# A mixture-of-experts loop whose steps are put in another order on every engine

## The chip, the cores and the metric

The kernel runs on one core of one Trainium2 chip. The metric is the device time of one launch in microseconds. Engines are named as the profile names them: PE is TensorE's products and PEld its weight loads, DVE is VectorE, ACT is ScalarE, POOL is GpSimd, SP is SyncE, which only issues transfers here.

## What is computed

Two layers of a decoder trunk, each a mixer followed by a mixture of experts. The change touches the mixture of experts alone. Each of 1,024 tokens goes to two of 16 experts:

```python
def expert_block(args):
    xc, e = args
    return (jax.nn.silu(xc @ w_gate[e]) * (xc @ w_up[e])) @ w_down[e]
```

`w_gate` and `w_up` are 1024 x 512, `w_down` 512 x 1024, all float32. The tokens of an expert are padded to chunks of rows; the result is weighted and added to the residual by a later phase.

## The kernel before

`moe_phase` routes the tokens, and then loops over the 16 experts, and in each over its chunks of 128 rows (one to four here; 23 chunks in the first layer, 24 in the second). In the code `j` counts chunks over all experts, and `e` is the expert.

**Split products.** TensorE multiplies a reduced float32 format. Each float32 operand is split into a high part, a cast, and a low part, the operand minus its high part. A product is three passes: high by low, low by high, high by high. The row's parts are `xhi`, `xlo` and `ahi`, `alo` (of the hidden rows); the weight's parts are `whi`, `wlo`. In the profile these are `x_high`, `hidden_low`, `w_high` and so on. Products name the weight first: `ps<-w_low,x_high` is the high part of the rows times the low part of the weight. Lines 195 to 197 are the three passes.

**Pieces.** An expert's weights are six pieces of 1 MiB: piece 0 and 2 the two halves of gate, 1 and 3 those of up, 4 and 5 those of down. SP loads them into four places (`w_raw`; piece 4 follows piece 1, and piece 5 piece 2, in the same place), so a load waits until the low part of the piece before it in that place has been taken. ScalarE makes the high part (`split_hi`, line 772, "cast"), VectorE the low part (`split_lo`, line 826), except of piece 0, which is GpSimd's (`first_lo`, line 690).

**A chunk.** GpSimd gathers its 128 rows (`gather`, lines 677 and 680). TensorE transposes them (`transpose_rows`, line 710). ScalarE and VectorE apply scale and shift to one half each (`h_part`, lines 777 and 831), ScalarE casts (`x_hi`, 783), VectorE subtracts (`x_lo`, 836). TensorE makes four hidden products (`hidden`, pieces 0 to 3). ScalarE takes SiLU of a gate half (787), VectorE multiplies by the up half (`gated`, 841), TensorE transposes the half (`transpose_hidden`, 726), ScalarE casts it (`a_hi`, 791), VectorE subtracts (`a_lo`, 846). TensorE makes the down product (`down`, pieces 4 and 5, two halves of columns). ScalarE and VectorE copy the two column halves (813, 866), and GpSimd stores the rows (697).

**Order.** Each engine has a program of its own, written out by hand, and waits for the others by semaphores. Within an engine nothing is overtaken. The order of calls in each `body` is thus what the change is about. `first(...)` runs its steps only in an expert's first chunk, `ahead(...)` only in its last chunk, and then for the next expert; otherwise both take a branch and add to a semaphore instead. GpSimd's two queues of work, descriptor writing for gathers and stores and the low part of piece 0, are one program too.

## Time and profile before

| | |
|---|---|
| median of 3 runs | 3123.18 us (3120.71 to 3125.25) |
| the profiled execution | 3121.95 us, span 3120.3 us |
| TensorE products | 2535.2 us busy, 81% of the span |
| VectorE | 1786.3 us, 57% |
| ScalarE | 1148.3 us, 37% |
| GpSimd | 940.0 us, 30% |
| mean granted TensorE clock | 0.905 of full speed |

Busy times are sums over the span; products overlap, so a busy TensorE is not one at its peak. The two expert loops lie at about 860 to 1350 us and 2546 to 3065 us of the span. The page's chain of work that ended last covers only the end of the program, so the loops are read from the waits and from the timeline.

### The profile page before, as it was taken

How to read it: one execution, taken by the hardware profiler on the slowest of the kernel's cores; microseconds unless marked ns; L12 is line 12 of the kernel's file. 1: busy time of each engine (PE TensorE's matmuls, PEld its weight loads, DVE VectorE, ACT ScalarE, POOL GpSimd, SP SyncE). 2: the span in 40 equal slices, each digit the busy share in tenths (PEclk: the TensorE clock that was granted, in tenths of full speed). 3: DMA queues.
4: the chain of work that ended last, by engine and by line, in shares of the span. 5: the costliest groups of instructions: out<-in, count | busy, mean ns of one | idle time of the engine just before them, and what ended most of it. 6: DMA issues, size and time to landing. Idle time of an engine off the chain costs nothing. (4 is left out here: it accounts for less than half of the span.)

```text
span 3120.3 us, 39719 instructions
## 1 busy us (share of the span) xinstructions
PE 2535.2 (81%) x13702; PEld 2037.7 (65%) x13703; DVE 1786.3 (57%) x1935; ACT 1148.3 (37%) x1532; POOL 940.0 (30%) x736
## 2 busy tenths in 40 slices
PE   2599838889489889946899999998998959988872
PEld 1479725658378788835776676685685549887762
DVE  6488765536575666563337437437436553557676
ACT  0421133341354555543223223224123433555663
POOL 0132049964032222230025107107105101232333
PEclk8799969999699999975898998999998879999996
DMA  9411003351475676551222222313203143558776
GB/s 396 154 41 42 13 31 105 122 182 34 165 274 207 245 266 249 208 216 56 70 85 78 88 85 84 81 51 120 86 28 121 48 170 134 212 192 308 268 288 224
DMA packets 121385, 454.46 MB, mean 146 GB/s; under 512 B 11824, under 2 KB 45104, under 8 KB 93648
## 3 DMA queue, kind: packets, MB, share of 16 engines
q1 hardware_dynamic: 102416, 376.73, 33.8%
q0 software_dynamic: 18880, 76.55, 6.8%
q8 instruction: 55, 0.90, 0.1%
q14 instruction: 34, 0.28, 0.0%
HBM read 395.96 MB, written 65.67 MB: 148 GB/s over the span
## 5 line engine op out<-in xcount | busy, mean ns | idle before, releaser
L195 PE MATMUL ps<-w_low,x_high 128*128 128x256 f32 x1504 | 436.5, 290 | 19.4 <-DVE x_low L836 18.7
L196 PE MATMUL ps<-w_high,x_low 128*128 128x256 f32 x1504 | 426.4, 283 | 0.0
L197 PE MATMUL ps<-w_high,x_high 128*128 128x256 f32 x1504 | 426.2, 283 | 0.0
L826 DVE TENSOR_TENSOR w_low<-w_raw,w_high 128x2048 fp32r<-128x2048 f32 x160 | 408.3, 2578 | 26.5 <-ACT w_high L772 25.1
L772 ACT CAST w_high<-w_raw 128x2048 fp32r<-128x2048 f32 x184 | 347.9, 1907 | 126.3 <-DMA w_raw<-in_experts 125.3
L2088 POOL TENSOR_SCALAR work<-work,small 128x256 f32<-128x256 f32 x128 | 162.9, 1273 | 578.4 <-DMA work<-acs_rows 332.4
L195 PEld LDWEIGHTS ps<-w_low,x_high 128*128 128x128 f32 x1504 | 289.2, 192 | 37.6 <-issue 33.0
L196 PEld LDWEIGHTS ps<-w_high,x_low 128*128 128x128 f32 x1504 | 289.4, 192 | 0.3
L197 PEld LDWEIGHTS ps<-w_high,x_high 128*128 128x128 f32 x1504 | 289.0, 192 | 0.0
L195 PE MATMUL ps<-ssm_h_low,piece_high 128*128 128x512 f32 x640 | 255.4, 399 | 20.0 <-DVE piece_low L2195 20.0
L196 PE MATMUL ps<-ssm_h_high,piece_low 128*128 128x512 f32 x640 | 252.0, 394 | 0.0
L197 PE MATMUL ps<-ssm_h_high,piece_high 128*128 128x512 f32 x640 | 251.9, 394 | 0.0
L2017 PE MATMUL ps<-work 128*128 128x512 f32 x512 | 235.2, 619 | 0.8 <-ACT work L2158 0.8
L195 PE MATMUL ps<-w_low,hidden_high 128*128 128x512 f32 x376 | 161.3, 429 | 72.5 <-DVE hidden_low L846 72.4
L690 POOL TENSOR_TENSOR w_low<-w_raw,w_high 128x2048 fp32r<-128x2048 f32 x30 | 143.9, 4798 | 214.9 <-ACT w_high L772 214.9
L1115 DVE SCALAR_TENSOR_TENSOR work<-work,mix x120 | 192.2, 1602 | 21.7 <-DVE work L1115 21.0
L2017 PEld LDWEIGHTS ps<-work 128*128 128x128 f32 x512 | 101.2, 200 | 123.7 <-issue 122.3
L697 POOL DMA_DIRECT2D yrows<-work x47 | 27.0, 575 | 491.0 <-DVE work L866 346.3
L195 PEld LDWEIGHTS ps<-ssm_h_low,piece_high 128*128 128x128 f32 x640 | 121.7, 190 | 47.4 <-DVE piece_low L2195 22.9
L197 PE MATMUL ps<-w_high,hidden_high 128*128 128x512 f32 x376 | 151.5, 403 | 0.0
L841 DVE TENSOR_TENSOR work<-ps,work 128x256 f32<-128x256 f32 x94 | 39.7, 422 | 194.6 <-ACT work L787 97.5
L196 PE MATMUL ps<-w_high,hidden_low 128*128 128x512 f32 x376 | 150.9, 401 | 0.0
(408 smaller groups left out, 5593.7 us busy)
## 6 DMA issues: line engine op xcount, KB each, us to landing
w_raw<-in_experts SPq DMA_DIRECT2D x192, 1024.0 KB, 6.3
work<-in_ada_w SPq DMA_DIRECT2D x6, 4096.0 KB, 18.7
work<-in_ada_w SPq DMA_DIRECT2D x96, 256.0 KB, 2.8
yrows<-work POOLq DMA_DIRECT2D x47, 512.0 KB, 3.0
work<-acs_rows SPq DMA_DIRECT2D x32, 512.0 KB, 7.8
work<-in_ssm_xbc SPq DMA_DIRECT2D x24, 512.0 KB, 3.4
work<-x_parked SPq DMA_DIRECT2D x24, 512.0 KB, 3.3
x_parked<-work SPq DMA_DIRECT2D x24, 512.0 KB, 2.6
```

The costliest lines, as they stand in the source:

```text
L195: nc.tensor.matmul(out_, lh, rl, start=start, stop=False)
L196: nc.tensor.matmul(out_, ll, rh, start=False, stop=False)
L197: return nc.tensor.matmul(out_, lh, rh, start=False, stop=stop)
L690: nc.gpsimd.tensor_tensor(wlo[:, 0], raw[:, 0], whi[:, 0].bitcast(f32), ALU.subtract).then_inc(lo_pool, 1)
L697: pool.dma_start(yrows[bass.ds(j * P, P), :], ysb).then_inc(y_stored, 16)
L772: nc.scalar.copy(whi[:, q], raw[:, slot[q]]).then_inc(hi_first if q == 0 else hi_last if q == 5 else hi_done, 1)
L826: nc.vector.tensor_tensor(wlo[:, q], raw[:, slot[q]], whi[:, q].bitcast(f32), ALU.subtract).then_inc(lo_done, 1)
L841: nc.vector.tensor_tensor(a_[:, h], ps[:, 2 * h + 1, 0:FH], sg_[:, h], ALU.mult).then_inc(a_ready, 1)
L1115: st.link(nc.vector.scalar_tensor_tensor(y, u, w, y, ALU.mult, ALU.add))
L2017: last = nc.tensor.matmul(ps[:, 6 + h], gT[a][:, k], ow[:, k, h * HALF:(h + 1) * HALF], start=(k == 0), stop=(k == GT - 1))
L2088: nc.gpsimd.tensor_scalar(mt[b][:, hh, 0:CHUNK], rbc[:, hd], acg[:, c * TPC, hd:hd + 1], 0.0, ALU.subtract, ALU.min)
```

## The change

All of it is in the loops of `moe_phase`; the arithmetic, the tiles and the loads stay. GpSimd gathers the rows of the chunk after next before it takes the low part of piece 0 and stores. TensorE makes each hidden product as eight products of one kind, then eight of the next (high by high, low by high, high by low), and each half of down likewise over both halves of columns; it transposes the next chunk's rows ahead of the product of piece 3. ScalarE's cast of piece 4 moves from the chunk before behind the first SiLU of the chunk that uses it, and `h_part` ahead of the next expert's cast of piece 0. VectorE's low parts of pieces 3 (and 4) stand in the expert's first chunk, `h_part` ahead of `a_lo` of the second half, and the next expert's low part of piece 1 ahead of the copy of the result. GpSimd has one low part, that of piece 0, as before.

```diff
@@ -690,13 +690,13 @@
                         nc.gpsimd.tensor_tensor(wlo[:, 0], raw[:, 0], whi[:, 0].bitcast(f32), ALU.subtract).then_inc(lo_pool, 1)
 
                     def body(e, j, first, ahead):
+                        pool.wait_ge(turned, j + 2)
+                        gather(j + 2)
                         ahead(lambda: first_lo(e + 1))
                         pool.wait_ge(y_act, j + 2)
                         pool.wait_ge(y_dve, j + 2)
                         pool.sem_inc(rows_seen, 1)
                         pool.dma_start(yrows[bass.ds(j * P, P), :], ysb).then_inc(y_stored, 16)
-                        pool.wait_ge(turned, j + 2)
-                        gather(j + 2)
                         pool.wait_ge(y_stored, j * 16 + 16)
                         pool.sem_inc(y_free, 1)
 
@@ -710,15 +710,32 @@
                             last = nc.tensor.transpose(ps[:, k // 4, (k % 4) * P:(k % 4 + 1) * P], xg[:, k * P:(k + 1) * P], ident)
                         last.then_inc(turned, 1)
 
-                    def hidden(j, e, q, done, ks=range(KD)):
-
-                        if ks[0] == 0:
-                            wait_lo(pe, e, q)
-                        for k in ks:
-                            w = slice(k * FH, (k + 1) * FH)
-                            last = three_passes(ps[:, q, 0:FH], xhi[:, k], xlo[:, k], whi[:, q, w], wlo[:, q, w], k == 0, k == KD - 1)
-                        if ks[-1] == KD - 1:
-                            last.then_inc(done, 1)
+                    def wait_hi(e, q):
+
+                        if q == 0:
+                            pe.wait_ge(hi_first, e + 1)
+                        elif q == 5:
+                            pe.wait_ge(hi_last, e + 1)
+                        else:
+                            pe.wait_ge(hi_done, e * 4 + q)
+
+                    def hidden_highs(e, q):
+
+                        wait_hi(e, q)
+                        for k in range(KD):
+                            nc.tensor.matmul(ps[:, q, 0:FH], xhi[:, k], whi[:, q, k * FH:(k + 1) * FH], start=(k == 0), stop=False)
+
+                    def hidden_low_x(q):
+
+                        for k in range(KD):
+                            nc.tensor.matmul(ps[:, q, 0:FH], xlo[:, k], whi[:, q, k * FH:(k + 1) * FH], start=False, stop=False)
+
+                    def hidden_low_w(e, q, done):
+
+                        wait_lo(pe, e, q)
+                        for k in range(KD):
+                            last = nc.tensor.matmul(ps[:, q, 0:FH], xhi[:, k], wlo[:, q, k * FH:(k + 1) * FH], start=False, stop=(k == KD - 1))
+                        last.then_inc(done, 1)
 
                     def transpose_hidden(j, h):
                         pe.wait_ge(a_ready, j * 2 + h + 1)
@@ -726,36 +743,48 @@
                             last = nc.tensor.transpose(ps[:, 4 + h, f * P:(f + 1) * P], a_[:, h, f * P:(f + 1) * P], ident)
                         last.then_inc(ta[h], 1)
 
-                    def down(e, h, col):
-
-                        for f in range(2):
-                            w = slice(f * D + col * HALF, f * D + (col + 1) * HALF)
-                            last = three_passes(ps[:, 6 + col], ahi[:, 2 * h + f], alo[:, 2 * h + f], whi[:, 4 + h, w], wlo[:, 4 + h, w],
-                                         h == 0 and f == 0, h == 1 and f == 1)
+                    def down(h, a, w, first=False, end=False):
+
+                        for col in range(2):
+                            for f in range(2):
+                                n_ = slice(f * D + col * HALF, f * D + (col + 1) * HALF)
+                                last = nc.tensor.matmul(ps[:, 6 + col], a[:, 2 * h + f], w[:, 4 + h, n_], start=(first and f == 0), stop=(end and f == 1))
                         return last
 
                     transpose_rows(0)
 
                     def body(e, j, first, ahead):
+                        pe.wait_ge(xhi_ready, j + 1)
+                        hidden_highs(e, 0)
                         pe.wait_ge(xlo_ready, j + 1)
-                        hidden(j, e, 0, gd[0])
-                        hidden(j, e, 1, ud[0])
-                        hidden(j, e, 2, gd[1])
-                        hidden(j, e, 3, ud[1], range(KD // 2))
+                        hidden_low_x(0)
+                        hidden_low_w(e, 0, gd[0])
+                        for q, done in ((1, ud[0]), (2, gd[1])):
+                            hidden_highs(e, q)
+                            hidden_low_x(q)
+                            hidden_low_w(e, q, done)
                         transpose_hidden(j, 0)
-                        hidden(j, e, 3, ud[1], range(KD // 2, KD))
-                        pe.wait_ge(alo_ready, j * 2 + 1)
-                        wait_lo(pe, e, 4)
+                        transpose_rows(j + 1)
+                        hidden_highs(e, 3)
+                        hidden_low_x(3)
+                        hidden_low_w(e, 3, ud[1])
+                        pe.wait_ge(ahi_ready, j * 2 + 1)
+                        wait_hi(e, 4)
                         pe.wait_ge(y_act, j + 1)
                         pe.wait_ge(y_dve, j + 1)
-                        down(e, 0, 0)
+                        down(0, ahi, whi, first=True)
+                        pe.wait_ge(alo_ready, j * 2 + 1)
+                        down(0, alo, whi)
                         transpose_hidden(j, 1)
-                        transpose_rows(j + 1)
-                        down(e, 0, 1)
+                        wait_lo(pe, e, 4)
+                        down(0, ahi, wlo)
+                        pe.wait_ge(ahi_ready, j * 2 + 2)
+                        wait_hi(e, 5)
+                        down(1, ahi, whi)
                         pe.wait_ge(alo_ready, j * 2 + 2)
+                        down(1, alo, whi)
                         wait_lo(pe, e, 5)
-                        down(e, 1, 0)
-                        down(e, 1, 1).then_inc(d_done, 1)
+                        down(1, ahi, wlo, end=True).then_inc(d_done, 1)
 
                     chunks(pe, body)
 
@@ -796,22 +825,22 @@
                     act.sem_inc(y_free, 1)
                     h_part(0)
                     x_hi(0)
-                    split_hi(0, 4, None)
 
                     def body(e, j, first, ahead):
                         silu(j, 0)
+                        first(lambda: split_hi(e, 4, None))
+                        a_hi(j, 0)
                         silu(j, 1)
+                        h_part(j + 1)
                         ahead(lambda: split_hi(e + 1, 0, j + 1))
-                        a_hi(j, 0)
                         first(lambda: split_hi(e, 5, None))
                         a_hi(j, 1)
-                        h_part(j + 1)
                         x_hi(j + 1)
                         ahead(lambda: split_hi(e + 1, 1, j + 1))
                         act.wait_ge(d_done, j + 1)
                         act.wait_ge(y_free, j + 1)
                         nc.scalar.copy(ysb[:, 0:HALF], ps[:, 6]).then_inc(y_act, 1)
-                        ahead(lambda: [split_hi(e + 1, q, j + 1) for q in (2, 3, 4)])
+                        ahead(lambda: [split_hi(e + 1, q, j + 1) for q in (2, 3)])
 
                     chunks(act, body)
 
@@ -850,21 +879,21 @@
                     split_lo(0, 2)
                     h_part(0)
                     x_lo(0)
-                    split_lo(0, 3)
 
                     def body(e, j, first, ahead):
                         gated(j, 0)
-                        first(lambda: split_lo(e, 4))
+                        first(lambda: [split_lo(e, 3), split_lo(e, 4)])
                         a_lo(j, 0)
                         gated(j, 1)
+                        h_part(j + 1)
+                        a_lo(j, 1)
                         first(lambda: split_lo(e, 5))
-                        a_lo(j, 1)
-                        h_part(j + 1)
                         x_lo(j + 1)
+                        ahead(lambda: split_lo(e + 1, 1))
                         dve.wait_ge(d_done, j + 1)
                         dve.wait_ge(y_free, j + 1)
                         nc.vector.tensor_copy(ysb[:, HALF:D], ps[:, 7]).then_inc(y_dve, 1)
-                        ahead(lambda: [split_lo(e + 1, q) for q in (1, 2, 3)])
+                        ahead(lambda: split_lo(e + 1, 2))
 
                     chunks(dve, body)
```

ScalarE, at the end of an expert's last chunk and the beginning of the next expert. Rows are instructions in program order with their line, here of the kernel before: the copy of the result, and, in a branch, three casts, of pieces 2, 3 and 4.

```order
L813 COPY work<-ps 128x512
L627 COMPARE_AND_BRANCH
L627 UNCONDITIONAL_BRANCH
L769 ISA
L772 CAST w_high_6024<-w_raw_6023 128x2048
L769 ISA
L772 CAST w_high_6024<-w_raw_6023 128x2048
L769 ISA
L772 CAST w_high_6024<-w_raw_6023 128x2048
L629 UNCONDITIONAL_BRANCH
```

The same engine in the changed kernel, from the first SiLU of a chunk on: piece 4's cast, in a branch, then `a_hi`, the second SiLU and `h_part`.

```order
L816 ACTIVATE work<-ps 128x256
L627 COMPARE_AND_BRANCH
L627 UNCONDITIONAL_BRANCH
L798 ISA
L801 CAST w_high_6024<-w_raw_6023 128x2048
L629 UNCONDITIONAL_BRANCH
L820 CAST hidden_high_6192<-ps 128x256
L816 ACTIVATE work<-ps 128x256
L804 REGISTER_ALU
L806 ACTIVATE x_gathered_6194<-ps,modc 128x128 x4
```

The third cast has left the end of the expert and stands behind the next chunk's first SiLU; before, two SiLUs followed each other behind it.

TensorE in the middle of the down product, in the kernel before: the second hidden half is transposed, then the next chunk's rows, and the three passes follow each other product by product (`hidden_high` and `hidden_low` are the hidden rows' parts).

```order
L726 MATMUL ps<-cst,work 128x128 x2
L708 ISA
L710 MATMUL ps<-cst,work 128x128 x8
L195 MATMUL ps<-w_low_6025,hidden_high_6192 128x512
L196 MATMUL ps<-w_high_6024,hidden_low_6193 128x512
L197 MATMUL ps<-w_high_6024,hidden_high_6192 128x512
```

The same in the changed kernel, from the first pass of the down product to the end of the chunk.

```order
L751 MATMUL ps<-w_high_6024,hidden_high_6192 128x512 x4
L751 MATMUL ps<-w_high_6024,hidden_low_6193 128x512 x4
L741 REGISTER_ALU
L743 MATMUL ps<-cst,work 128x128 x2
L649 REGISTER_ALU
L751 MATMUL ps<-w_low_6025,hidden_high_6192 128x512 x4
L751 MATMUL ps<-w_high_6024,hidden_high_6192 128x512 x4
L751 MATMUL ps<-w_high_6024,hidden_low_6193 128x512 x4
L649 REGISTER_ALU
L751 MATMUL ps<-w_low_6025,hidden_high_6192 128x512 x4
```

The products that read the low part of piece 5 were four of the last twelve, the first of them the first; now they are the last four of the chunk. The eight transposes of rows (line 710) have left this place and stand ahead of piece 3.

## Rows read from the trace of the kernel before

**Rows 1.** The page, first part: busy us, share and instructions of each engine

```profile
PE 2535.2 (81%) x13702; PEld 2037.7 (65%) x13703; DVE 1786.3 (57%) x1935; ACT 1148.3 (37%) x1532; POOL 940.0 (30%) x736
```

**Rows 2.** Stretches: length, busy us of PE, PEld, DVE, ACT, POOL, clock, DMA share, GB/s

```profile
2546.39:2762.07 215.68, 208.21 (x1452) 191.12 (x1453) 92.50 (x127) 88.36 (x131) 41.28 (x34) 0.99 0.43 155
2567.14:2604.11 36.97, 36.97 (x264) 34.40 (x265) 9.74 (x20) 8.71 (x19) 3.52 (x6) 1.00 0.16 58
2897.86:3044.60 146.74, 120.49 (x794) 106.96 (x793) 111.15 (x90) 92.26 (x97) 50.86 (x24) 0.97 0.80 297
```

**Rows 3.** Waits in layer 1's loop: who waited for whom, us in total, times, longest

```profile
PEld ps L195 <- DVE w_low L826: 45.2, 32, 2.8
PE ps L195 <- DVE hidden_low L846: 38.4, 31, 2.4
PEld ps L726 <- DVE work L841: 13.4, 15, 1.8
```

**Rows 4.** Timeline of TensorE: start, us, instruction, idle time ahead and its end

```profile
1137.45 0.28 PE L197 MATMUL ps<-w_high,x_high 128*128 128x256 f32 x1
...
1138.17 0.28 PE L197 MATMUL ps<-w_high,x_high 128*128 128x256 f32 x1
...
1158.95 0.38 PE L195 MATMUL ps<-w_low,x_high 128*128 128x256 f32 x1 [0.67 <-DVE x_low L836]
...
1181.68 0.39 PE L195 MATMUL ps<-w_low,hidden_high 128*128 128x512 f32 x1
...
1182.14 0.39 PE L197 MATMUL ps<-w_high,hidden_high 128*128 128x512 f32 x1
...
1183.18 0.38 PE L195 MATMUL ps<-w_low,x_high 128*128 128x256 f32 x1 [0.66 <-DVE x_low L836]
```

**Rows 5.** Timeline of ScalarE in the chunk from 1158.95

```profile
1167.60 1.90 ACT L772 CAST w_high<-w_raw 128x2048 fp32r<-128x2048 f32 x1 [4.15 <-DMA w_raw<-in_experts]
1169.41 0.65 ACT L787 ACTIVATE work<-ps 128x256 f32<-128x256 f32 x2
1169.94 1.90 ACT L772 CAST w_high<-w_raw 128x2048 fp32r<-128x2048 f32 x1
...
1175.76 1.50 ACT L777 ACTIVATE x_gathered<-ps,modc 128x128 f32<-128x128 f32 x4 [0.50 <-PE ps L710]
1180.74 1.05 ACT L783 CAST x_high<-x_gathered 128x1024 fp32r<-128x1024 f32 x1 [3.47 <-DVE x_gathered L831]
```

**Rows 6.** Timeline of VectorE in the same chunk

```profile
1170.16 2.28 DVE L826 TENSOR_TENSOR w_low<-w_raw,w_high 128x2048 fp32r<-128x2048 f32 x1
...
1173.95 5.08 DVE L826 TENSOR_TENSOR w_low<-w_raw,w_high 128x2048 fp32r<-128x2048 f32 x1 [0.85 <-ACT w_high L772]
1178.96 0.41 DVE L846 TENSOR_TENSOR hidden_low<-ps,hidden_high 128x256 fp32r<-128x256 f32 x1
...
1181.82 1.23 DVE L836 TENSOR_TENSOR x_low<-x_gathered,x_high 128x1024 fp32r<-128x1024 f32 x1 [1.18 <-ACT x_high L783]
```

**Rows 7.** Timeline of GpSimd in this chunk and the two before it

```profile
1118.51 0.20 POOL L677 COPY small<-small 128x1 uint32 x1
1119.54 0.99 POOL L680 DMA_INDIRECT work<-hrows,small  x1 [0.83 <-POOL small L677]
1127.72 4.58 POOL L690 TENSOR_TENSOR w_low<-w_raw,w_high 128x2048 fp32r<-128x2048 f32 x1 [7.19 <-ACT w_high L772]
...
1137.60 0.80 POOL L677 COPY small<-small 128x1 uint32 x1
1139.23 2.20 POOL L680 DMA_INDIRECT work<-hrows,small  x1 [0.83 <-POOL small L677]
...
1171.93 4.95 POOL L690 TENSOR_TENSOR w_low<-w_raw,w_high 128x2048 fp32r<-128x2048 f32 x1 [7.10 <-ACT w_high L772]
```

**Rows 8.** The loads of weight pieces in layer 1's loop (line 660): issue to landing

```profile
DMA to landing us min/median/max: 4.7/6.3/8.8
```

**Rows 9.** A stretch behind a wait, columns as in rows 2

```profile
2918.40:2921.80 3.40, 3.40 (x10) 2.62 (x9) 1.93 (x4) 2.60 (x2) 0.00 (x0) 0.51 0.88 306
```

## The prediction

> **What bounds the kernel now.** I read the page first. TensorE is the busiest engine, at 81% of the span, but its two expert loops are only about 1,000 us of 3,120 [rows 1], and the change touches these alone. So I went to stretches of the loops. In a run of 36.97 us in which TensorE works through two chunks that neither start nor end an expert, it is busy in all of it: 18.5 us a chunk [rows 2]. In six experts of one chunk each, one behind the other, a chunk takes 146.74 / 6 = 24.5 us, with 120.5 us of TensorE busy and the DMA engines at 0.80 [rows 2]. The difference, 6 us, is lost only where an expert's weights are split in the same chunk that uses them. Counted on TensorE's timeline, the 47 chunks of both layers are 17 of these "singles" with another expert behind them (mean 24.2 us), 12 pairs of an expert's first and last chunk, 3 chunks between such a pair, the two last experts and layer 0's first. A pair: 215.68 us hold four pairs and three chunks between [rows 2], (215.68 - 3 x 18.5) / 4 = 40.1; layer 0's pairs give the same mean.
>
> The list of waits says what holds TensorE: VectorE's low part of a weight piece, the low part of the hidden rows, and the product of SiLU and up [rows 3]. A single that starts at 1158.95 and is followed at 1183.18 [rows 4] shows the places. ScalarE casts piece 4 as soon as it has landed, after 4.15 us of waiting, and the two SiLUs stand behind it at 1169.41 [rows 5]: TensorE waits for the first half's hidden rows, up to 1.8 us and 13.4 us in layer 1 [rows 3]. VectorE's low part of piece 5 then takes 5.08 us instead of 2.28, because GpSimd's low part of the next expert's piece 0 (lo0) runs from 1171.93 to 1176.88: VectorE starts at 1173.95 and ends 2.15 us after GpSimd does [rows 6, 7]. Behind it stand a_lo (1178.96), VectorE's half of h_part, then ScalarE's x_hi, which waits 3.47 us (1180.74), and x_lo (1181.82) [rows 5, 6]. All half of TensorE's down product of 12 products, and the next chunk, come after that.
>
> **TensorE's own work** does not change: products of 256 columns follow each other every 0.12 us (six steps in 0.72), those of 512 every 0.23 [rows 4]. A piece's hidden product is 24 x 0.12 = 2.87 us, one pass over one half of down 4 x 0.23 = 0.91 us. A chunk without a wait is 18.25 us: the 18.5 above less a wait of about 0.25 for the hidden rows' low part.
>
> **The changed single, step by step**, from the chunk's first product (t = 0). TensorE: piece 0 done at 2.9, piece 1 at 5.75, piece 2 at 8.6, transposes until 9.7, piece 3 until 12.6, then six passes of 0.91 with the second hidden transpose among them, end at 18.25. The last pass is the only one that needs the low part of piece 5 (I call it lo5).
> I follow the work that goes round from one lo5 to the next:
> - lo5 ends; piece 2 of the next expert is issued 0.2 us later, and lands after 4.7 to 8.8 us, median 6.3 [rows 8]. It has few loads beside it then, so I take 4.9. Sum 5.1.
> - ScalarE: casts of pieces 2 and 3 (1.9 and 1.8), SiLU 0.3, cast of piece 4 (1.85), a_hi 0.4 (as many columns as a SiLU), SiLU 0.3, h_part 1.5, cast of the next expert's piece 0, 1.9 [rows 5]. Sum 15.1. The four casts are 1.9 each; that h_part is now ahead of the last one is what makes it end at about t = 14.0. In the kernel before it ended at 1171.84, t = 12.9.
> - GpSimd takes over 0.1 us later and needs 4.58 us [rows 7]; lo5 waits for it and ends 2.2 us later. Sum 22.0.
>
> So the period is **22.0 us** where it was 24.2, and lo5 ends at t = 20.9 against 20.1 before (1179.03). The gain comes from what stands behind lo5: before, 1179.03 to 1183.18 is 4.15 us; now it is one pass, 0.1 + 0.91, since x_hi and the first pass of the next chunk no longer need lo5, and x_lo (1.23 us behind lo5) is done before the second pass wants it. The wait for lo5 stays: TensorE would reach the last pass at about 17.9, with 0.6 for late casts, and waits 3.0 us. 17 x 2.2 = **37 us**.
> Bounds: with every landing at the median, the period is 23.4; at 18.25 TensorE would be the bound.
>
> **Pairs.** No GpSimd low part falls into a first chunk, so lo5 waits for its own cast. Counted the same way, piece 4 is issued when the chunk starts plus 3, lands at 8, its cast ends at 10, piece 3's and 4's low parts (2.2 each, moved into this chunk) at 12.3, a_lo at 12.7 against 13.5 when TensorE wants it; lo5 about 0.4 to 1.4 late. I take 19.0 (18.6 to 19.6) where a mean first chunk has 21.1 of the pair's 40.1. TensorE's wait for the SiLU behind piece 4's cast goes. The last chunk loses its 0.5 us wait for a_lo: 18.3 where it was 19.0. GpSimd's low part now blocks x_lo until t = 18, but TensorE begins with the high pass, and wants x_lo at 19.2. 40.1 - 37.3 = 2.8, times 12 = **33 us**. Bounds 2.2 to 3.3 a pair.
>
> **The rest.** Layer starts 1 us each (high pass ahead of x_lo), the last experts 0.7 each: **3 us**. Extra branches of ScalarE and VectorE (a skip each) 0 to 0.1 us a chunk, the nearest being turns of the loop that show no gap of TensorE; I take 2 us as a loss. The gather issued ahead of the store is 0.8 + 0.83 + 2.2 us of GpSimd [rows 7]: from t = 9.7 it ends at 13.5, just ahead of the cast that lo0 waits for, so it costs nothing by about 0.5 us; a later gather is paid in full. The store itself leaves later by nothing: it waits for y in both.
>
> **The clock.** After 7 of the 17 waits of 2.8 us the records show half speed, for 3.4 us each time (2918.4 to 2921.8 at 0.51) [rows 9]. After the new wait only one pass and the next chunk's first product can pay for that, 1.7 us, of which 0.5 is hidden by ScalarE's chain: 7 x 1.2 = **8 us** lost. The Trainium skill's "TensorE: Matmul & The Clock Gate", section "HAM oscillation — how this bites in real kernels", tells of loops in which the wait between bursts puts each burst at the lower clock. By that every single would pay, 17 x 1.2 = 20 us instead of 8, and the sum would be 51 us. The rows show 7 of 17, and the wait hardly grows, so the sum goes by 7.
>
> **Sum.** 37 + 33 + 3 - 2 - 8 = 63 us. The profiled execution took 3121.95 us (span 3120.3), 1.2 us under the median of the runs shown: 3121.95 - 63 = 3059, and **3060 us** on the median's side. A change under 0.2% (6 us) could not be told from none.
>
> **Rivals.**
> A, landings: the loads of a single are six of 1 MiB, with a gather and a store of half of one, in 22.0 us instead of 24.2. At 0.80 for 24.5 us that is a share of 0.89 [rows 2]; all engines busy, it would be 0.80 x 24.5 = 19.6 us. So the period is not set by the DMA engines, but landings may lengthen. Each 1 us on piece 2's landing is 17 us, and about 5 on pairs. Landings 1 to 2 us longer give 3080 to 3105. The Trainium skill's "DMA: Bandwidth & Descriptors", section "Bandwidth", has a core's transfers from HBM bound by about 358 GB/s. By it, as an estimate, 7.3 MB of a single need 20.5 us. That too is under 22.0, and changes what the fast rival can reach, not the sum.
> B, fast: landings short enough that GpSimd begins at the old 12.9; the singles take 20.2 to 21. 3030 to 3045.
> C, clock: half speed after each new wait, 12 us more than forecast: 3072, within my range.
> D, slower: GpSimd's low part is queued behind the wait for the transposes and the gather. Its index copy and its descriptor writing took 0.80 and 2.2 us where VectorE's low parts were running [rows 7], against 0.20 and 1.0 elsewhere, and now they meet the low parts of pieces 3 and 4, which were moved to the same place. Each 1 us that lo0 starts later is 17 us. From 3.7 us on (lo0 at t = 17.8 instead of 14.1) the 63 us are used up; at 5 us, the time is 3145. Against it: it would need the gather to take twice the 3.8 us of these rows.
> E, no change: the split is bound by slots (a piece's load waits for the low part of the piece that was there), and both loads and casts around it stay as late as now: singles at 24.2, only pairs gain, clock as now: 3122 - 34 = 3088. Only with D's half beside it is nothing left: 3117 to 3129.
>
> **How the numbers follow.** Forecast with C 58%, A 20%, B 10%, D 7%, E's nothing-left 5%. Predicted 3060; the range 3028 to 3103 takes in B and nearly all of A and leaves out the ends. Faster: 58 + 20 + 10 = 0.88; same 0.05; slower 0.07.
>
> **What would show it.** Chunks of singles at 22.0 us from first product to first product, pairs at 37.3, chunks between at 18.25. TensorE's waits for hidden rows' low part (38 us in layer 1 [rows 3]) under 5; a wait of about 3 us ahead of the last pass of 17 chunks, ended by VectorE's w_low; none for x_lo. ScalarE's cast of piece 4 with no SiLU behind it. GpSimd's w_low starting 14 us into a single. Wrong: ScalarE waiting for DMA by more than about 2 us ahead of piece 2 or piece 0, GpSimd's gather ending after t = 14.5, half speed in most singles, or a wait of TensorE ahead of the first high pass.

## The result and the profile after

The changed kernel takes **3103.51 us** (median of 6 runs, 3099.52 to 3109.14), the kernel before 3120.74 on the same chip (6 runs): a ratio of **0.9946 [0.9931, 0.996]**, 17 us faster. The forecast was 63 us; the time lies just above the range. The span of the profiled execution is 3100.8 us.

The page's first part and three stretches of layer 1's loop: four pairs with three chunks between, two such chunks, and the last five experts of one chunk (columns as in [rows 2]).

```profile
PE 2557.3 (82%) x13702; PEld 2073.9 (67%) x13703; DVE 1796.9 (58%) x1935; ACT 1141.7 (37%) x1532; POOL 907.0 (29%) x736
```

```profile
2532.00:2748.00 216.00, 213.93 (x1520) 199.75 (x1521) 106.18 (x133) 91.96 (x135) 40.65 (x37) 0.99 0.47 166
2571.70:2608.35 36.65, 36.65 (x266) 34.43 (x264) 10.67 (x20) 12.52 (x22) 8.09 (x7) 1.00 0.17 57
2900.80:3024.58 123.78, 107.19 (x661) 97.09 (x661) 89.55 (x76) 75.98 (x79) 37.22 (x20) 0.87 0.79 295
```

Two chunks between take 36.65 us, 18.3 each, as forecast. Five singles take 123.78, which is 24.8 each, no less than the 24.5 of [rows 2], and the clock has fallen from 0.97 to 0.87. Counted on TensorE's timeline over both layers, the means in us are:

| | before | forecast | after |
|---|---|---|---|
| 17 singles | 24.18 | 22.0 | **24.40** (23.5 to 25.3) |
| 12 pairs | 40.0 | 37.3 | **38.66** |
| first chunk of a pair | 21.06 | 19.0 | 20.34 (19.1 to 21.8) |
| last chunk of a pair | 18.96 | 18.3 | 18.32 |
| half speed in the loops, us | 20.5, 6 ends of singles | 7 ends of singles, as counted before | 99.0, 17 ends of singles |

The waits of TensorE in layer 1's loop (who waits for whom: us in total, times, longest; first products, then weight loads):

```profile
PE ps L751 <- DVE w_low L855: 29.7, 15, 3.0
PE ps L726 <- issue: 8.3, 9, 1.2
PE ps L726 <- ACT x_high L812: 2.8, 1, 2.8
PE ps L751 <- ACT hidden_high L820: 1.3, 2, 0.7
```

```profile
PEld ps L751 <- DVE w_low L855: 36.0, 15, 3.5
PEld ps L726 <- issue: 17.7, 15, 3.1
```

Two of the three waits of [rows 3] are gone, and that for `x_lo`: no row is left for the hidden rows' low part (38.4 us before) or for the product of SiLU and up. One wait of size is left, for piece 5's low part ahead of the last pass: 36.0 us on the weight loads, 45.2 for `w_low` in [rows 3]. Behind it stands a new one, "issue", ahead of the next chunk's first product.

A single behind a pair, from 2876.76 to 2900.80, shows where its time goes. GpSimd first:

```profile
2881.01 0.58 POOL L699 DMA_DIRECT2D yrows<-work  x1 [4.64 <-DVE work L895]
2888.75 0.98 POOL L677 COPY small<-small 128x1 uint32 x1 [7.17 <-issue]
2890.56 0.99 POOL L680 DMA_INDIRECT work<-hrows,small  x1 [0.82 <-POOL small L677]
2891.58 4.58 POOL L690 TENSOR_TENSOR w_low<-w_raw,w_high 128x2048 fp32r<-128x2048 f32 x1
```

The store of `y` is issued at 2881.01 and lands 5.7 us later; GpSimd waits for that landing (line 700, the end of its chunk). Before the change stores landed sooner. The 47 stores of both loops, before (line 697) and after (line 699):

```profile
DMA to landing us min/median/max: 2.9/3.0/3.4
```

```profile
DMA to landing us min/median/max: 2.9/5.8/8.3
```

In the 17 singles it was 3.0 to 3.4 us before, and is 5.3 to 7.7 now: at its issue two or three loads of 1 MiB are still under way, where one at most was before. After the landing GpSimd turns its expert loop, and the gather's index copy begins at 2888.75, 2.1 us after the landing, though the transposes it is queued behind had ended at 2886.74. The low part of piece 0 (lo0) begins when the gather's descriptors are written, 14.8 us into the chunk. Next VectorE and TensorE at the end of the same chunk:

```profile
2893.56 4.76 DVE L855 TENSOR_TENSOR w_low<-w_raw,w_high 128x2048 fp32r<-128x2048 f32 x1
2898.24 1.21 DVE L865 TENSOR_TENSOR x_low<-x_gathered,x_high 128x1024 fp32r<-128x1024 f32 x1
```

```profile
2894.26 1.07 PE L751 MATMUL ps<-w_high,hidden_low 128*128 128x512 f32 x4
2898.37 1.48 PE L751 MATMUL ps<-w_low,hidden_high 128*128 128x512 f32 x4 [3.04 <-DVE w_low L855]
2900.80 2.07 PE L726 MATMUL ps<-w_high,x_high 128*128 128x256 f32 x8 [0.96 <-issue]
```

TensorE waits 3.04 us for piece 5's low part (lo5), does the last pass, stands still for 0.96 us, and then makes eight products of 256 columns in 2.07 us, where they took 1.12 at full speed. The clock from the last pass on, in a stretch in which the DMA engines are at 0.98:

```profile
2899.10:2905.93 6.83, 5.87 (x26) 5.16 (x26) 3.92 (x4) 3.28 (x3) 0.58 (x1) 0.50 0.98 360
```

What TensorE does in the "issue" time of a later single is in the rows of its sequencer (line, operation and count: least, median and most ns, first and last start):

```profile
L634 PEldq TENSOR_LOAD <-small x1: 311/311/311, 2948.5 to 2948.5; - x1
L634 PEldq FUSED_REGOPS  x1: 151/151/151, 2948.8 to 2948.8; - x1
...
L635 PEldq TENSOR_LOAD <-small x1: 307/307/307, 2949.2 to 2949.2; - x1
```

These are the two register loads with which an expert begins (how many chunks, and which is its first). The sequencer stands at the wait for lo5 until 2947.7, turns both loops until 2950.1, 2.4 us, and only then issues the next chunk. Four products, 1.2 us together, lie beside it.

The chunk after that turn shows the loads (ScalarE):

```profile
2952.60 3.71 ACT L801 CAST w_high<-w_raw 128x2048 fp32r<-128x2048 f32 x2 [3.04 <-DMA w_raw<-in_experts]
2956.22 0.37 ACT L816 ACTIVATE work<-ps 128x256 f32<-128x256 f32 x1
2959.60 1.91 ACT L801 CAST w_high<-w_raw 128x2048 fp32r<-128x2048 f32 x1 [3.01 <-DMA w_raw<-in_experts]
```

Pieces 2, 0 and 4 are issued within 3.4 us of each other, the store comes 1.2 us behind, and the third of these, piece 4, lands 8.3 us after its issue. Its cast waits 3.01 us. In all 17 singles this cast waits for its landing, 2.3 to 4.2 us, where the forecast had no wait, and ScalarE's cast of piece 0 further on ends at 14.87 on average, where it had 14.0.

### The profile page after: what moved, and what is told of

It reads as the page before. It is cut to its first block and busy times, and to the rows that moved or that the text cites. A ratio compares the mean times of both kernels' runs of the same rounds, so it can differ in the third digit from the quotient of the medians.

```text
span 3100.8 us, 40066 instructions
## 1 busy us (share of the span) xinstructions
PE 2557.3 (82%) x13702; PEld 2073.9 (67%) x13703; DVE 1796.9 (58%) x1935; ACT 1141.7 (37%) x1532; POOL 907.0 (29%) x736
## 5 line engine op out<-in xcount | busy, mean ns | idle before, releaser
L726 PE MATMUL ps<-w_high,x_high 128*128 128x256 f32 x1504 | 235.0, 303 | 20.9 <-issue 15.4
L726 PEld LDWEIGHTS ps<-w_high,x_high 128*128 128x128 f32 x1504 | 210.2, 206 | 36.1 <-issue 34.7
L731 PE MATMUL ps<-w_high,x_low 128*128 128x256 f32 x1504 | 225.8, 296 | 0.0
L677 POOL COPY small<-small 128x1 uint32 (+1 forms) x51 | 39.3, 770 | 617.9 <-PE ps L710 318.9
L737 PE MATMUL ps<-w_low,x_high 128*128 128x256 f32 x1504 | 218.4, 290 | 0.0
L731 PEld LDWEIGHTS ps<-w_high,x_low 128*128 128x128 f32 x1504 | 209.1, 206 | 0.0
L737 PEld LDWEIGHTS ps<-w_low,x_high 128*128 128x128 f32 x1504 | 202.3, 200 | 0.0
L751 PE MATMUL ps<-w_low,hidden_high 128*128 128x512 f32 x376 | 116.0, 432 | 54.8 <-DVE w_low L855 54.8
L690 POOL TENSOR_TENSOR w_low<-w_raw,w_high 128x2048 fp32r<-128x2048 f32 x30 | 138.5, 4615 | 18.1 <-ACT w_high L801 17.6
L197 PEld LDWEIGHTS ps<-ssm_h_high,piece_high 128*128 128x128 f32 x640 | 121.6, 190 | 25.8
L196 PEld LDWEIGHTS ps<-ssm_h_high,piece_low 128*128 128x128 f32 x640 | 121.7, 190 | 24.5
```

Of the source, the lines that this page charges most:

```text
L196: nc.tensor.matmul(out_, ll, rh, start=False, stop=False)
L197: return nc.tensor.matmul(out_, lh, rh, start=False, stop=stop)
L690: nc.gpsimd.tensor_tensor(wlo[:, 0], raw[:, 0], whi[:, 0].bitcast(f32), ALU.subtract).then_inc(lo_pool, 1)
L726: nc.tensor.matmul(ps[:, q, 0:FH], xhi[:, k], whi[:, q, k * FH:(k + 1) * FH], start=(k == 0), stop=False)
L731: nc.tensor.matmul(ps[:, q, 0:FH], xlo[:, k], whi[:, q, k * FH:(k + 1) * FH], start=False, stop=False)
L737: last = nc.tensor.matmul(ps[:, q, 0:FH], xhi[:, k], wlo[:, q, k * FH:(k + 1) * FH], start=False, stop=(k == KD - 1))
```

## The experiments

Four things thus stand near lo0 or behind lo5: half speed in the chunk's first piece, the landing of piece 4, GpSimd's queue, and the loop's turn. All 18 experiments are edits of the changed kernel; times are against the kernel before on the same chip, and means of singles and half speed (us) are from the traces. "Behind a pair" and "behind a single" say which chunk came ahead.

| | median us | ratio to before | singles | half speed in the loops |
|---|---|---|---|---|
| changed kernel | 3103.51 | 0.9946 [0.9931, 0.996] | 24.40 | 99.0 |
| e1_load_order | 3126.00 | 1.0013 [1.0003, 1.0023] | 25.26 | 99.0 |
| e2_half_loads | 3079.12 | 0.9868 [0.9846, 0.989] | 23.57 | 64.8 |
| e3_short_lo0 | 3054.21 | 0.979 [0.9768, 0.9812] | 21.93 | 3.4 |
| e4_cast0_early | 3092.06 | 0.991 [0.9888, 0.9932] | 24.04 | 95.6 |
| e5_lo0_in_4 | 3119.26 | 0.9976 [0.9962, 0.999] | 25.05 | 92.2 |
| e6_lo0_vector | 3087.00 | 0.9878 [0.9853, 0.9903] | 23.42 | 10.2 |
| e7_warm | 3156.50 | 1.0097 [1.0063, 1.013] | 23.73 | 0 |
| e8_lo5_pass_earlier | 3108.74 | 0.9945 [0.9929, 0.9961] | 24.44 | 75.1 |
| e9_warm_and_order | 3155.86 | 1.0095 [1.0061, 1.0128] | 23.60 | 3.4 |
| e10_vector_and_order | **3079.23** | **0.9861 [0.9845, 0.9877]** | 22.39 | 17.1 |
| e11_cast0_late | 3085.92 | 0.988 [0.9864, 0.9897] | 22.65 | 23.9 |
| e12_gather_behind | 3218.52 | 1.0297 [1.028, 1.0315] | 27.61 | 184.3 |
| e13_all_three | 3162.23 | 1.0132 [1.0109, 1.0154] | 23.73 | 13.7 |
| e14_store_wait | 3102.56 | 0.9934 [0.9917, 0.9951] | 24.26 | 92.2 |
| e15_warm_order_store | 3137.02 | 1.0047 [1.0029, 1.0065] | 22.68 | 0 |
| e16_order_store | 3108.22 | 0.9944 [0.9927, 0.9961] | 24.04 | 71.7 |
| e17_early_registers | 3091.59 | 0.9897 [0.9873, 0.9921] | 23.79 | 47.8 |
| e18_all_registers | 3130.39 | 1.0015 [1.0003, 1.0027] | 22.01 | 0 |

e7, e9, e13, e15 and e18 add 24 products to every chunk, about 2.9 us in chunks that have no wait to cover them (last chunks take 21.2), so of these the singles are read, not the total.

### The loads, lo0 and the casts

**e1_load_order.** SP issues piece 4 ahead of the next expert's piece 0:

```diff
-                        load(e, 0)
                         load(e - 1, 4)
+                        load(e, 0)
                         load(e - 1, 5)
```

> SyncE issues the load of an expert's piece 4 ahead of the load of the next expert's piece 0; nothing else differs from the changed kernel. Theory L (landing): in an expert of one chunk, piece 4 is the third load of a burst (pieces 2, 0, 4 within 3.4 us), lands 8.3 us after its issue, and its cast, SiLU, h_part, the cast of piece 0, GpSimd's low part and VectorE's low part of piece 5 follow one another behind it, so that landing sets the period of 24.5 us. Then piece 4 lands within 6.5 us of its issue, the period falls to 22 to 23, and the kernel to 3065 to 3080 us. Theory G (GpSimd): the period is set by the gather and the low part on GpSimd and the lock with VectorE; then nothing changes, 3100 to 3106. Theory C (clock): the half clock behind each wait makes the transposes late that h_part waits for; nothing changes either.

Singles got longer, which none of the three theories expected, 25.26: behind a pair 26.6 to 27.2, behind a single 24.4 on average. The landing of piece 4 was early now, and lo0 later than ever. GpSimd in the single behind a pair that starts at 2897.17:

```profile
2901.39 0.58 POOL L699 DMA_DIRECT2D yrows<-work  x1 [4.64 <-DVE work L895]
2912.76 0.18 POOL L677 COPY small<-small 128x1 uint32 x1 [10.79 <-issue]
2913.76 0.99 POOL L680 DMA_INDIRECT work<-hrows,small  x1 [0.82 <-POOL small L677]
2914.78 4.54 POOL L690 TENSOR_TENSOR w_low<-w_raw,w_high 128x2048 fp32r<-128x2048 f32 x1
```

The store landed 9.3 us after its issue instead of 5.7, behind loads that now came in one burst, and lo0 17.6 us into the chunk. What holds lo0 here shows at e13.

**e2_half_loads.** Each load moves half of a piece's columns, so that half of the weights is left out:

```diff
-                        sp.dma_start(raw[:, slot[q]], src)...
+                        sp.dma_start(raw[:, slot[q], 0:PW // 2], src[:, 0:PW // 2])...
```

> Each load of a weight piece in the loop brings only half of the columns (512 KB instead of 1 MiB); every wait and every instruction stays. Leaves out half of the weights of all but the first pieces. Theory L: no landing takes over 6 us, ScalarE's waits for DMA all but go, the period of experts of one chunk falls from 24.5 to 20.5 to 21.5, the kernel to 3030 to 3050 us. G: the period stays above 23.5, under 15 us are gained. C: as G.

Singles of 23.57, 0.83 less: landings cost something, but with half the bytes 1.6 us of the miss are still there. The store lands sooner too, 3.5 to 5.5 us after its issue in singles instead of 5.3 to 7.7.

**e3_short_lo0.** GpSimd's low part over 256 of 2,048 columns:

```diff
-                        nc.gpsimd.tensor_tensor(wlo[:, 0], raw[:, 0], ...
+                        nc.gpsimd.tensor_tensor(wlo[:, 0, 0:FH], raw[:, 0, 0:FH], ...
```

> GpSimd's low part of piece 0 covers 256 of 2048 columns, some 0.7 us instead of 4.6 us. Leaves out 7/8 of the low part of piece 0. L and G both have this low part on the round that sets the period: VectorE's low part of piece 5 takes 2.3 us everywhere, and the period falls by 3 to 4 us to 20.5 to 21.5 where nothing else is late; the kernel to 3035 to 3055. C: TensorE's wait ahead of the last pass of 3.0 us goes, so the half clock goes in nearly all experts of one chunk. If the period falls by less than 1.5 us, landings alone set it.

Singles of 21.93: lo0 starts as late as in the changed kernel (15.17 us in, against 15.16), but lo5 ends at 19.5 and not 21.9. So lo0 is on the round that sets the period.

**e4_cast0_early.** ScalarE's cast of piece 0 right behind the first SiLU:

```diff
                         silu(j, 0)
+                        ahead(lambda: split_hi(e + 1, 0, j + 1))
                         first(lambda: split_hi(e, 4, None))
...
-                        ahead(lambda: split_hi(e + 1, 0, j + 1))
```

> ScalarE's cast of the next expert's piece 0 stands right behind the first SiLU, ahead of piece 4's cast, where ScalarE waits 3.0 us for piece 4; nothing else differs from the changed kernel. L: the round then is piece 4's landing, its cast, VectorE's low part of piece 4, and so on to the low part of piece 5, without h_part and the cast of piece 0; GpSimd's low part runs about 5 us earlier and blocks VectorE's low parts of pieces 3 and 4 instead of piece 5's. Period 22 to 23.5, kernel 3070 to 3090. G: GpSimd's low part is still queued behind the wait for the transposes and the gather, so it starts at most 1.5 us earlier: period 23 to 24, kernel 3085 to 3100.

The cast ended at 7.65 on average instead of 14.87, and lo0 still began at 14.81, where it was 15.16: 0.03 behind the gather's end (14.78). The cast was not alone.

**e5_lo0_in_4** cuts lo0 into four instructions of 512 columns; **e6_lo0_vector** gives it to VectorE, ahead of the low part of piece 1:

```diff
-                        ahead(lambda: first_lo(e + 1))
...
-                        ahead(lambda: split_lo(e + 1, 1))
+                        ahead(lambda: [split_lo(e + 1, 0), split_lo(e + 1, 1)])
```

> GpSimd takes the low part of piece 0 in four instructions of 512 columns instead of one of 2048; nothing else differs from the changed kernel. Theory W (wait on GpSimd's lock, with what follows from it): VectorE's low part of piece 5 then waits for one quarter at most, 1.2 us, instead of 2.1 to 2.5 us; TensorE's wait ahead of the last pass falls from 2.5 to 3.0 us to under 1.5, the half clock behind it goes in most experts of one chunk, and their period falls from 24.4 to 22 to 22.8 us; kernel 3060 to 3080. Rival L (landing of piece 4 alone): no more than 1 us of the period goes, 3088 to 3100.

> VectorE takes the low part of piece 0, in 2.3 us, ahead of that of piece 1 at the end of an expert, and GpSimd none. W: no low part of piece 5 takes more than 2.3 us, the wait ahead of the last pass falls under 1 us, the half clock goes; but piece 1's low part, and with it the load of piece 4, comes 2.3 us later behind the low part of piece 5: period 22.5 to 23.5, kernel 3070 to 3090. L: the later load of piece 4 is paid in full: period 24 to 26, kernel 3100 to 3130.

Cut in four, lo5 still waited for all that was left of lo0 in 14 of 17 singles: it took 5.0 to 5.9 us, and these singles 25.6 on average. In one of them, lo0 and lo5:

```profile
2912.13 5.00 POOL L692 TENSOR_TENSOR w_low<-w_raw,w_high 128x512 fp32r<-128x512 f32 x4
```

```profile
2914.10 5.18 DVE L858 TENSOR_TENSOR w_low<-w_raw,w_high 128x2048 fp32r<-128x2048 f32 x1
```

In the other three lo5 came in between two of the four and took 2.33 to 2.35 us; `x_lo` behind it then took 2.3 and the low part of piece 1 3.4, yet these singles took 22.2 to 23.0, what theory W expected of all. The mean of 25.05 thus mixes two cases. On VectorE there is no stall (lo5, `x_lo`, then lo0 and the low part of piece 1 together):

```profile
2880.43 2.28 DVE L856 TENSOR_TENSOR w_low<-w_raw,w_high 128x2048 fp32r<-128x2048 f32 x1
2882.63 1.22 DVE L866 TENSOR_TENSOR x_low<-x_gathered,x_high 128x1024 fp32r<-128x1024 f32 x1
2883.77 4.48 DVE L856 TENSOR_TENSOR w_low<-w_raw,w_high 128x2048 fp32r<-128x2048 f32 x2
```

The two low parts cost 2.24 each, less than the 2.48 that lo0 put on lo5 alone (4.76). Singles fell to 23.42.

**e7_warm.** 24 products that feed nothing stand ahead of the wait for lo5, so that TensorE works through it:

```diff
+                        for _ in range(24):
+                            nc.tensor.matmul(ps[:, 4, 2 * P:4 * P], ahi[:, 0], whi[:, 4, 0:2 * P], start=True, stop=True)
                         wait_lo(pe, e, 5)
```

**e9_warm_and_order** is e7 with e1's order of loads.

> 24 further products of 256 columns into an unused half of a PSUM bank, right ahead of the wait for the low part of piece 5, so that TensorE works where it waited. The result is untouched; chunks that had no wait there get 2.9 us longer, so the period is read from the trace, in experts of one chunk that follow each other. Theory T (two chains of nearly equal length from one low part of piece 5 to the next h_part: TensorE's last pass, turn of the loop and half-speed piece 0, 14.0 us, and the landing of piece 4 with its cast and SiLU, 14.4 us): piece 0's product takes 2.9 us instead of 4.6, but the period falls by less than 0.7 us, as the landing remains. Theory C (clock alone): the period falls by 1.5 to 2 us, to 22.5 to 23. Theory L (landing alone): nothing changes.

> The further products and the load of piece 4 ahead of that of the next piece 0, which alone made the kernel slower. T: both chains get shorter together, the period of experts of one chunk that follow each other falls to 22 to 23 us, 1.5 to 2.5 us under each of the two alone. L: 24.4, as the order of loads alone has not helped. C: the same as with the further products alone.

Half speed was gone, and piece 0 took 3.10 us in every single (4.31 on average after the change, 4.6 to 5.5 behind a single). Singles: 23.73 and 23.60, a fall of 0.67 and 0.13; the 22 to 23 that theory T had for e9 did not come. In e9 the cast ends at 13.29, 1.6 us earlier than after the change, and lo0 waits for the gather until 14.32.

**e10_vector_and_order** is e6 with e1's order; **e11_cast0_late** is e10 with the cast of piece 0 behind `x_hi`, next to that of piece 1.

> VectorE takes the low part of piece 0 (as in the run in which it alone did that), and SyncE issues piece 4 ahead of the next piece 0. Theory T (the chains behind the low part of piece 5 are nearly equal; the lock with GpSimd and with it the half clock are gone, so what is left is the landing of piece 4): now the order of the loads pays, piece 4 lands 1.5 to 2 us earlier, the period of experts of one chunk falls from 23.4 to 21.5 to 22.3, the kernel to 3050 to 3070. If landing has no share: 23.4, 3080 to 3090.

> As the run with VectorE and the order of loads, and ScalarE casts the next expert's piece 0 behind x_hi instead of ahead of piece 5's cast, since VectorE needs it only after the low part of piece 5. T: the cast of piece 5 and all that follows comes 1.8 us earlier, where piece 5 has landed by then; period 20.5 to 21.5, kernel 3035 to 3060. If the landing of piece 5 holds it instead: no change against the run before it.

e10 is the fastest complete kernel here: 0.9861 of before, singles of 22.39 with 17.1 us of half speed left and the loop's turn as it was. Theory T had 3050 to 3070 us for it, so 9 us are missing. e11 gains nothing on it: ScalarE then waits 2.76 us for piece 5's landing. Five late singles of e10 show what holds it now (columns as in [rows 2]):

```profile
2889.61:3000.12 110.51, 96.01 (x660) 85.31 (x661) 89.18 (x81) 75.52 (x81) 8.63 (x15) 1.00 0.86 330
```

The DMA share is 0.86 where it was 0.79, and its casts of pieces 2, 4 and 5 wait for landings.

**e12_gather_behind** puts the gather back behind the store, as it was before the change:

```diff
-                        pool.wait_ge(turned, j + 2)
-                        gather(j + 2)
                         ahead(lambda: first_lo(e + 1))
...
+                        pool.wait_ge(turned, j + 2)
+                        gather(j + 2)
                         pool.wait_ge(y_stored, j * 16 + 16)
```

> GpSimd's order is put back to that of the kernel before: low part of piece 0, store, then the gather; all else as changed. If the gather ahead of the low part is what makes it start late (0.5 to 1 us in experts of one chunk), the low part starts as soon as piece 0 is cast and the period falls by up to 1 us: kernel 3085 to 3095. Against it stands that the gather then waits for the copies of the result and lands 7 to 9 us later, where TensorE now wants the rows earlier, ahead of piece 3: TensorE waits 1 to 3 us for rows, period 25 to 26.5, kernel 3115 to 3145. I expect the second.

```profile
PE ps L710 <- DMA work<-hrows,small: 42.9, 12, 8.6
```

TensorE, which transposes earlier now, waits up to 8.6 us for the gathered rows (12 times in layer 1's loop), and the kernel is 3% slower than before, 3218.52 us where 3115 to 3145 was expected. With the transposes where they now stand, the move of the gather had to be made; its price is that lo0 stands behind it.

### The store's landing

**e13_all_three** puts lo0 ahead of the gather in e9:

```diff
+                        ahead(lambda: first_lo(e + 1))
                         pool.wait_ge(turned, j + 2)
                         gather(j + 2)
-                        ahead(lambda: first_lo(e + 1))
```

> The full-clock products ahead of the last wait and the load order of the run before, and GpSimd's low part of piece 0 ahead of its gather: all three of the starts that tie are moved at once (piece 0 at full clock, piece 4's load out of the burst, the gather behind the low part). The extra products add about 2.9 us to every chunk that is not a single, so the total stays above the kernel before; the singles are what is read. Theory T (three starts tie, and nothing else stands ahead of the low part): the low part starts where ScalarE's cast of piece 0 ends, at about 13.4 of a single instead of 14.3, and singles are 22.7 us instead of 23.6. Rival 1 (the chain through landings runs behind the low part too, and a fourth start stands close): singles 23.3 or more. Rival 2 (the gather, now about 20.5 into the chunk, comes too late for the next chunk's transposes, as it did behind the store): singles above 24.5.

23.73 and not 22.7: the theory of three starts fell. In 13 of the 17 singles lo0 began 2.28 to 2.31 us behind the landing of the previous chunk's store. The same holds in the other traces: after the change the index copy never begins earlier than 2.05 us behind that landing, and in e9 always at 2.04 to 2.09. After the change it is 2.1 us or less in 11 of the 17 singles. The other six stand behind a single, and there the transposes, which start late behind half speed, hold the copy.

**e14_store_wait** moves that wait alone, from behind the store to behind the next chunk's gather and lo0; **e15_warm_order_store** does it on top of e9, **e16_order_store** on top of e1:

```diff
                         ahead(lambda: first_lo(e + 1))
+                        pool.wait_ge(y_stored, j * 16 + 16)
+                        pool.sem_inc(y_free, 1)
                         pool.wait_ge(y_act, j + 2)
...
-                        pool.wait_ge(y_stored, j * 16 + 16)
-                        pool.sem_inc(y_free, 1)
+                        if type(e) is int:
+                            pool.wait_ge(y_stored, j * 16 + 32)
```

(The last expert still waits at its end, and a small transfer ahead of the loop starts the count at 16.)

> One edit of the changed kernel: GpSimd's wait for the landing of the previous chunk's y store stands behind the gather and the low part (and ahead of the next store) instead of right behind the store. Theory S (in the run with all three starts moved, the low part began 2.3 us behind the store's landing in the singles where no cast was later; in the changed kernel the gather's index copy begins 2.05 to 2.1 us behind it in 11 of 17 singles and never earlier): the index copy then begins 0.2 us behind the transposes, 10.1 into a single behind a pair instead of 12.0, and the low part begins with the cast, 14.4 instead of 14.8 there; where a single follows a single the transposes end at 11.4 to 12.6 and little is gained. Singles 24.1 instead of 24.4, about 3,098 us. Theory T (three starts alone): no change, 24.4.

> The same edit on top of the run with products ahead of the last wait and the other load order. There the low part began 4.1 us behind the store's landing in every single (landing 10.1 to 10.9, low part 14.2 to 15.1) and the cast had ended at 13.3. Theory S: the low part begins with the cast, at 13.4, and singles are 22.7 us instead of 23.6. Rival (the store's landing is chance, a landing or a cast stands close behind): 23.3 or more. The extra products keep the total above the kernel before.

> The same edit on top of the other load order alone (which made singles longer, 25.26 us, and those behind a pair 26.6 to 27.2). Theory S: there the store lands at 13.3 to 13.8 and the low part began 4.1 us behind it; with the edit it begins with the cast, at about 14.0, and those singles come to 23.2; the others stay at about 24.2, bound by piece 0 at half speed. Mean 23.9, about 3,100 us. Rival (the loads themselves are late in that order): singles behind a pair stay above 26.

Singles of 24.26 (e14), 22.68 (e15) and 24.04 (e16), where 24.1, 22.7 and 23.9 were expected. In e9 and in e15, GpSimd in a single behind a pair (from 2934.53 and from 2923.76):

```profile
2936.17 0.58 POOL L699 DMA_DIRECT2D yrows<-work  x1 [4.92 <-DVE work L897]
2946.41 0.18 POOL L677 COPY small<-small 128x1 uint32 x1 [9.66 <-issue]
2947.41 0.99 POOL L680 DMA_INDIRECT work<-hrows,small  x1 [0.82 <-POOL small L677]
2948.43 4.63 POOL L690 TENSOR_TENSOR w_low<-w_raw,w_high 128x2048 fp32r<-128x2048 f32 x1
```

```profile
2925.41 0.58 POOL L701 DMA_DIRECT2D yrows<-work  x1 [4.94 <-DVE work L899]
2933.82 0.87 POOL L677 COPY small<-small 128x1 uint32 x1 [7.83 <-PE ps L713]
2935.51 0.99 POOL L680 DMA_INDIRECT work<-hrows,small  x1 [0.82 <-POOL small L677]
2937.07 4.63 POOL L690 TENSOR_TENSOR w_low<-w_raw,w_high 128x2048 fp32r<-128x2048 f32 x1 [0.57 <-ACT w_high L806]
```

In the first the wait ahead of the copy ends in "issue", 11.9 us in. In the second the transposes (TensorE) end it, 10.1 us in, and ScalarE's cast ends the wait ahead of lo0, 13.3 us in. In e14 the copy also begins 10.15 us into the singles behind a pair, takes 0.18 to 2.30 us there, the long ones beside VectorE's low parts, and lo0 begins at 14.38 on average instead of 14.72: in the three with a long copy at the gather's end, in the other three with the cast.

### The loop's turn behind lo5

**e8_lo5_pass_earlier** exchanges the two last passes, so that eight products lie behind the wait for lo5:

```diff
-                        pe.wait_ge(alo_ready, j * 2 + 2)
-                        down(1, alo, whi)
                         wait_lo(pe, e, 5)
-                        down(1, ahi, wlo, end=True).then_inc(d_done, 1)
+                        down(1, ahi, wlo)
+                        pe.wait_ge(alo_ready, j * 2 + 2)
+                        down(1, alo, whi, end=True).then_inc(d_done, 1)
```

> TensorE's pass with the low part of piece 5 goes one place ahead, so that eight products stand behind the wait instead of four. What it tests is the idle stretch of 1.2 us ahead of the next chunk's first product, which the profile calls issue. If it is the turn of the loop (branch, two register loads) that four products are too short to hide, it falls to 0.5 us or less, and the time from the low part of piece 5 to the next chunk stays at 2.1 to 2.3 us: period 24 to 24.6, kernel 3095 to 3108. If it is a wait for something else, it stays at 1.2 us and the period grows by 0.9 us, kernel 3112 to 3125.

The idle time ahead of the next chunk fell to 0.3 us in layer 1's loop (once), that for lo5 grew to 44.4 from 29.7, and singles stayed at 24.44. The pass that covers the turn had to be done behind lo5 too, 0.9 us of it: from lo5 to the next chunk it was 3.22 us instead of 2.47, where 2.1 to 2.3 was expected.

**e17_early_registers** loads the two registers ahead of the wait for lo5, on TensorE alone; **e18_all_registers** does it on top of e15:

```diff
+                        if type(e) is not int:
+                            pe.reg_mov(regs[0], pe.value_load(nch_i[0:1, bass.ds(e + 1, 1)], ...))
+                            pe.reg_mov(regs[1], pe.value_load(first_i[0:1, bass.ds(e + 1, 1)], ...))
                         wait_lo(pe, e, 5)
```

> One edit of the changed kernel: TensorE loads the two registers of the next expert (its number of chunks and its first chunk) ahead of the wait for piece 5's low part, and not between that wait and the next chunk. In the changed kernel the expert's turn on TensorE's sequencer begins when that wait ends and takes 2.36 us (2947.75 to 2950.11: two branches, two register loads of 0.31 with their bounds); four products of 1.2 us lie beside it, and 1.2 us stay idle. The loads and their bounds are 1.4 us of it, so the idle time should go in both theories, and the next chunk begin 1.3 us behind the low part instead of 2.5. Theory P (the turn is on the round that sets the period): singles 23.2 us instead of 24.4. Theory R (the round goes from the low part over the store of y and the loads to the next low part, and TensorE's turn lies beside it, as the run with the two last passes exchanged hints, whose idle time went without a gain): 24.1 to 24.4, and the time goes into the wait ahead of the last pass.

> The same edit on top of the run with products ahead of the last wait, the other load order and the store's wait moved, whose singles were 22.68 us. There neither the store nor half speed nor the gather held the low part of piece 0; it began with the cast, and the cast stands behind the transposes, h_part and so behind the chunk's own first product. Both theories expect the turn to be on the round here: singles 21.5 us. If the loads take over at once (each lands after its slot's low part, which is counted from the previous low part), 22.3 or more. The extra products keep the total above what the singles alone would give.

From lo5 to the next chunk 1.39 us on average, where it was 2.47. TensorE behind the wait for lo5 in e17:

```profile
2890.79 2.07 PE L755 MATMUL ps<-w_low,hidden_high 128*128 128x512 f32 x4 [3.05 <-DVE w_low L865]
2892.66 1.70 PE L730 MATMUL ps<-w_high,x_high 128*128 128x256 f32 x8
```

No "issue" row is left, and the kernel takes 3091.59 us, a ratio of 0.9897 where the changed one has 0.9946. The singles lie between the two theories: six singles behind a pair fell from 23.97 to 22.56, the eleven behind a single from 24.63 to 24.46. The first gain the turn in full. The others hardly gain: their lo0 starts 0.92 us later, counted from the chunk's first product, so what is counted from lo5 sets their period. e8 agrees: those behind a pair got 1.0 us longer there, the others did not. In e18 the same split: 21.3 behind a pair, 22.4 behind a single, mean **22.01**.

## Why the prediction was wrong

The forecast held in its **pairs' last chunks, chunks between and TensorE's own work** (18.32 against 18.25 to 18.3), in the waits that go away, in the wait of about 3 us ahead of the last pass, and in what lo0 costs lo5: from lo0's start to lo5's end 6.8 us, forecast and found. It failed in the term of the singles, 37 us, which came out as a loss of 4 (17 x 0.22). The period was to be 22.0 and was 24.40, by two steps of the working and a count:

- "**from t = 9.7 it ends at 13.5, just ahead of the cast that lo0 waits for, so it costs nothing by about 0.5 us**" The gather ended at 15.02, and lo0 started at 15.16 instead of 14.1. I costed the three pieces of the gather and missed what stands ahead of it on GpSimd: the wait for the previous chunk's store, and the turn of GpSimd's expert loop behind it. The text even said that the store "waits for y in both", and did not ask who waits for the store, nor when it lands: after 5.3 to 7.7 us in singles, not 3.0 to 3.4 as before. The cast itself ended at 14.87 and not at 14.0, so by these numbers lo0 would have been some 0.8 us late even with the gather on time. Rival D named the place and the price (17 us for each us), but sought the delay inside the gather.
- "**one pass, 0.1 + 0.91**" behind lo5. It was 2.47: the pass and 1.2 us of a loop turn whose register loads no product covers. The forecast took turns of the loop to be free since they show no gap; those were turns without a wait close ahead of them, or, in the singles of before, with waits for `x_lo` behind them that hid them (0.66 and 0.67 us in [rows 4]).
- The **7 drops of the clock** were 6 of the 17 singles in the trace of before (the seventh stands at the end of layer 0's first chunk), and became 17 of 17. Rival C had this, at 12 us. The products' wait grew from 2.4 to 2.7 us on average, up to 1.3 us of standing still came behind it, and 12 of the 17 stretches of half speed lasted 6.8 us instead of 3.4. Piece 0 of the next chunk, forecast done at 2.9, was done at 4.31.
- "**I take 4.9**" for piece 2's landing held (4.6 to 4.9). But piece 4 was not there when its cast stood in line: behind a single, as the third of a burst of three and a store, it took 7.8 to 8.4 us; behind a pair it took 5.0 to 5.7 but was issued 3.1 us into the chunk. I had put all of rival A on piece 2.

A ladder of runs, each with one edit more, gives these their size in the singles: 24.40 after the change; 23.73 with full speed (e7); 23.60 with the loads in the other order (e9); 22.68 with the store's wait moved (e15); 22.01 with the register loads moved (e18). The sum of the steps is 2.39 us, the whole of the miss in singles (17 x 2.39 = 41 us, 37 and the loss of 4). The period that is left lies by the one forecast, and so do its steps: lo0 at 13.86 (14.1 was forecast), lo5's end at 20.63 (20.9), the next chunk 1.38 behind it (1.0). That the means agree to 0.01 is chance: they mix 21.3 behind a pair and 22.4 behind a single, under an order of loads that the forecast did not have. Taken alone they give 0.67 (e7), a loss of 0.86 (e1), 0.14 (e14) and 0.61 (e17), since they stand beside one another: the cast that lo0 waits for ended at 14.87, the gather at 15.02. The size of a step in the ladder thus depends on what went before it.

**Pairs** gained 1.36 each instead of 2.8, 16 us of 33. All of the miss is in first chunks: those behind a pair take 19.1 to 19.6, near the 19.0 forecast, those behind a single 20.4 to 21.8. The latter, 21.05 on average, start in half speed. With half speed all but gone and lo0 short (e3) they still take 20.25, so by this half speed is not the most of it; what the rest is, no run took apart, and the cause of this part of the miss stays open. Starts of the layers (1.3 us each) and the last experts (1.4 together) gave 4 us. Together -4 + 16 + 4 is 16, near the 17 measured.

The failure signs listed with the forecast all showed: ScalarE waiting for DMA by over 2 us ahead of piece 2, the gather ending after 14.5, half speed in most singles, TensorE standing still ahead of the first high pass.

## What to carry to other kernels

When a step is moved on an engine, write down everything that its queue does between the last thing known to be on time and the new place, the waits for its own transfers and the turn of its loop included, and count what will be under way beside those transfers: the store's landing of before, 3.0 to 3.4 us, was 5.3 to 7.7 after. A loop whose turn is hidden today is priced again when fewer instructions stand behind its last wait: here two register loads cost 0.7 us of a chunk. And where several starts end within half a microsecond of each other, forecast the gain of the set, not of the one that shows last.
